# End of an expert stage: rooms of the second and third choice exchanged, an earlier fetch, and gate and residual of two token tiles on GpSimd

## Chip, cores and metric

One core of one Trainium2 chip runs the kernel. The metric is the device time of one execution in microseconds; the median of three runs stands for a kernel.

## What is computed

Two transformer blocks over 512 tokens of width 1024, in float32. The first ends with a mixture of 32 experts, of which each token takes four; the change lies where their outputs are joined and added to the residual:

```python
def moe_ffn(h, w_router, b_router, w1, b1, w2, b2):
    logits = xt @ w_router + b_router
    top_v, top_e = lax.top_k(logits, TOP_K)            # 4 of 32 experts
    weights = jax.nn.softmax(top_v, axis=-1)
    ...
        hcat = x_pad[tok] @ w1[e] + b1[e]
        act = x_glu * jax.nn.sigmoid(SWIGLU_ALPHA * x_glu) * (x_lin + 1.0)
        return act @ w2[e] + b2[e]
    ...
    out = jnp.sum(y[dest].reshape(T, TOP_K, D) * weights[..., None], axis=1)

# first block:   x = x + g_f * moe_ffn(h, ...)
# second block:  h = rms_norm(x) ...  (its first step needs x of all tokens)
```

## The kernel before

The kernel is one long program in stages; within a stage each engine has its own instruction list, ordered by semaphore waits written out by hand, and a barrier of all engines ends the stage. Tokens lie on 128 partitions in four tiles (TT = 4) of 1024 values each.

**The expert pass (`experts_pass`, line 2238).** Experts run one after another, 0 to 31. GpSimd gathers an expert's token rows from DRAM (`gather`, line 2378), TensorE multiplies upward and downward against weights that ScalarE rounds and VectorE splits into two parts (lines 2510 and 2588), ScalarE reads the output out of PSUM (line 2526), and GpSimd scatters its rows to `y_rows` in DRAM (`scatter`, line 2386), counted in `y_stored[0]` for even and `y_stored[1]` for odd experts. The weight rooms are slots of a ring; `halves_used` counts the weight halves that TensorE has done with, 12 for each expert, and reaches 12 E - 4 when the last expert's upward groups are done. A second pass for overfull experts is skipped here; each engine reads a count for that (line 2291) and branches.

**The rows come back.** A token's four choices are sorted by expert number, so the first is known after expert 28, the second after 29, the third after 30 and the last after 31. `y_rows` has a token's choices in neighbouring rows; one load brings the rows of one choice for one tile, 512 KB. SP's list (lines 2719 to 2742), in order: the first choice's four loads; a wait for `halves_used` (2731), for expert 29 (2732) and for expert 30 (2733); the loads of the second and of the third choice; the first weight tile of the next block; a wait for the last weights and for expert 31 (2738); the last choice's four loads, each with a semaphore of its own; the second weight tile. Rooms (`y_of`, line 2689): the first choice lands in `xn_tok`, which becomes the running sum `total`; the second in ring slots 2 and 3, free when the last upward group is done; the third in `x_rows` (the room of the gathered rows) and a part of `hfT`; the last in ring slots 8 and 9.

**VectorE's list (lines 2786 to 2817).** It scales the first choice with its weights (line 2789), adds the second and third times theirs (line 2794), tile by tile. For tile 0 it then multiplies by the gate g_f (2796) and adds x (2798) while the last choice is awaited, so that behind its rows two operations are left: last times weight times gate (2803), and the sum (2805). Tiles 1 to 3 take three each behind the last rows: add the weighted last (2807), times gate (2809), plus x (2811). Each finished tile gives `x_ready` to ScalarE, which squares and sums it (2770) and takes the root (2772); VectorE inverts the root (`invert`, line 2782) one tile later, and ScalarE scales the rows (2763). The last tile's rows VectorE scales itself (2817), and before that it splits a weight slot (2815). `dve.drain()` stands between operations where one reads what the other wrote. GpSimd has nothing to do after the last scatter.

Of the kernel before, what the change touches and what calls it, by code (L numbers as in the profile page):

```python
# [27 lines left out]
ALU = mybir.AluOpType  # L28
# [4 lines left out]
TT = T // P  # L33
D = 1024
# [277 lines left out]
def build(nc, a, out):  # L312
    ctx = ExitStack()
    with ctx:
# [7 lines left out]
        x_tok, x_part = twin(nc, ctx, "x_tok", [P, TT, D])  # L322
        xn_tok, xn_part = twin(nc, ctx, "xn_tok", [P, TT, D])
# [95 lines left out]
        gate_rows = sb(first_block, "gate_rows", [P, 2, D])  # L419
# [1557 lines left out]
        soft = sb(moe, "soft", [P, TT, TOPK])  # L1977
# [260 lines left out]
        def experts_pass(rounds, prefetched, sems, joined, routed=None):  # L2238
# [345 lines left out]
            def on_vector(dve):  # L2584
# [101 lines left out]
        rooms = lambda n: ring.buf[:, n:n + 2, :].rearrange("p s n -> p (s n)").rearrange("p (t d) -> p t d", t=TT)  # L2686
        tiles_of = lambda x: [x[:, t, :] for t in range(TT)]
        turned_room = hfT[:, 0:4, :].rearrange("p k n -> p (k n)")
        y_of = [tiles_of(xn_tok), tiles_of(rooms(2)),
                [x_rows[:, 0, :], x_rows[:, 1, :], turned_room[:, 0:D], turned_room[:, D:2 * D]], tiles_of(rooms(8))]  # L2690
        junk = rooms(10)
        pass_sems = ["hot_ready", "table_ready", "table_read", "x_turned", "xg_rounded", "xg_ready", "up_read",
                     "glu_ready", "act_ready", "hidden_ready", "turned", "hid_rounded", "hid_ready", "y_read", "y_free",
# [4 lines left out]
                      "weights_ready", "weights_turned", "tables_made", "rows_cleared", "bias_made", "parts_rounded", "parts_ready"]  # L2698
        with stage(*pass_sems, *[f"tiles_loaded{n}" for n in range(8)], *[f"late_{n}" for n in pass_sems], *[f"late_tiles_loaded{n}" for n in range(8)],
                   *NORM, *route_sems, "joined", "first_rows", "second_rows", "third_rows", *[f"last_rows{t}" for t in range(TT)], "x_ready", "tiles_loaded",  # L2700
                   "next_loaded", "unit_rounded", "rooted", "inverted") as (
                block, *sems):
            n = len(pass_sems)
            of_route = 2 * n + 16 + len(NORM)
            routing = sems[of_route:of_route + len(route_sems)]
            joined, first_rows, second_rows, third_rows, *last_rows, x_ready, tiles_loaded, next_loaded, unit_rounded, rooted, inverted = \
                sems[of_route + len(route_sems):]
            of_router, in_pass = route(sems[2 * n + 16:of_route], *routing)
            tables_made, rows_cleared, h_ready, h_stored, parts_ready = (routing[route_sems.index(n)] for n in ("tables_made", "rows_cleared", "h_ready", "h_stored", "parts_ready"))
            of_pass = experts_pass(0, True, sems[0:n + 8], joined, (tables_made, rows_cleared, h_ready, h_stored, parts_ready, in_pass))  # L2710
            of_rounds = experts_pass(T // P - 1, False, sems[n + 8:2 * n + 16], joined)
            halves_used = sems[n - 1]

            @block.sync
            def _(sp):
                of_router[0](sp, of_pass[6])
                of_pass[0](sp)
                of_rounds[0](sp)
                rows_of = lambda j: y_rows[:, :].rearrange("(t p j) d -> j p t d", p=P, j=TOPK)[j]
                sp.wait_ge(y_stored[0], 16 * (E // 2 - 1))  # L2720
                sp.wait_ge(y_stored[1], 16 * (E // 2 - 2))
                def load_rows(j, landed):
                    for t in range(TT):
                        sp.dma_start(y_of[j][t], rows_of(j)[:, t, :]).then_inc(landed, 16)

                def load_tile(u):
                    tile, dims = first_tiles[u]
                    sp.dma_start(ring.view(ring.buf, u, dims), tile).then_inc(next_loaded if u else tiles_loaded, 16)

                load_rows(0, first_rows)  # L2730
                sp.wait_ge(halves_used, 12 * E - 4)
                sp.wait_ge(y_stored[1], 16 * (E // 2 - 1))
                sp.wait_ge(y_stored[0], 16 * (E // 2))
                load_rows(1, second_rows)
                load_rows(2, third_rows)
                load_tile(0)
                sp.wait_ge(halves_used, 12 * E)
                sp.wait_ge(y_stored[1], 16 * (E // 2))
                for t in range(TT):
                    sp.dma_start(y_of[3][t], rows_of(3)[:, t, :]).then_inc(last_rows[t], 16)  # L2740
                load_tile(1)
                sp.wait_ge(next_loaded, 16)

            @block.gpsimd
            def _(pool):
                of_router[1](pool)
                of_pass[1](pool)
                of_rounds[1](pool)

            @block.tensor  # L2750
            def _(pe):
                of_router[2](pe)
                of_pass[2](pe)
                of_rounds[2](pe)

            @block.scalar
            def _(act):
                of_router[3](act, of_pass[5])
                of_pass[3](act)
                of_rounds[3](act)  # L2760
                def scale_rows(t):
                    act.wait_ge(inverted, t + 1)
                    nc.scalar.activation(xn_tok[:, t, :], x_tok[:, t, :], ACT.Identity, scale=small[:, 8 + t:9 + t], bias=0.0)

                act.wait_ge(halves_used, 12 * E)
                act.wait_ge(tiles_loaded, 16)
                nc.scalar.activation(ring.part[:, 4, :], ring.buf[:, 0, :], ACT.Copy).then_inc(unit_rounded, 1)
                for t in range(TT):
                    act.wait_ge(x_ready, t + 1)
                    nc.scalar.activation(junk[:, t, :], x_tok[:, t, :], ACT.Square, accum_out=small[:, 8 + t:9 + t])  # L2770
                    act.drain()
                    nc.scalar.activation(small[:, 12 + t:13 + t], small[:, 8 + t:9 + t], ACT.Sqrt, scale=1.0 / D, bias=col("eps")).then_inc(rooted, 1)
                    if t:
                        scale_rows(t - 1)

            @block.vector
            def _(dve):
                of_router[4](dve)
                of_pass[4](dve)
                of_rounds[4](dve)  # L2780
                def invert(t):
                    dve.wait_ge(rooted, t + 1)
                    nc.vector.reciprocal(small[:, 8 + t:9 + t], small[:, 12 + t:13 + t])
                    dve.drain().then_inc(inverted, 1)

                total, gate = xn_tok, gate_rows[:, 1, :]
                dve.wait_ge(first_rows, 16 * TT)
                for t in range(TT):
                    nc.vector.tensor_scalar(total[:, t, :], total[:, t, :], soft[:, t, 0:1], None, ALU.mult)
                for j, rows in ((1, second_rows), (2, third_rows)):  # L2790
                    dve.wait_ge(rows, 16 * TT)
                    dve.drain()
                    for t in range(TT):
                        nc.vector.scalar_tensor_tensor(total[:, t, :], y_of[j][t], soft[:, t, j:j + 1], total[:, t, :], ALU.mult, ALU.add)
                dve.drain()
                nc.vector.tensor_tensor(total[:, 0, :], total[:, 0, :], gate, ALU.mult)
                dve.drain()
                nc.vector.tensor_tensor(total[:, 0, :], total[:, 0, :], x_tok[:, 0, :], ALU.add)
                for t in range(TT):
                    last, weight = y_of[3][t], soft[:, t, 3:4]  # L2800
                    dve.wait_ge(last_rows[t], 16)
                    if t == 0:
                        nc.vector.scalar_tensor_tensor(last, last, weight, gate, ALU.mult, ALU.mult)
                        dve.drain()
                        nc.vector.tensor_tensor(x_tok[:, t, :], total[:, t, :], last, ALU.add).then_inc(x_ready, 1)
                    else:
                        nc.vector.scalar_tensor_tensor(total[:, t, :], last, weight, total[:, t, :], ALU.mult, ALU.add)
                        dve.drain()
                        nc.vector.tensor_tensor(total[:, t, :], total[:, t, :], gate, ALU.mult)
                        dve.drain()  # L2810
                        nc.vector.tensor_tensor(x_tok[:, t, :], x_tok[:, t, :], total[:, t, :], ALU.add).then_inc(x_ready, 1)
                    if t:
                        invert(t - 1)
                dve.wait_ge(unit_rounded, 1)
                nc.vector.tensor_tensor(ring.part[:, 0, :], ring.buf[:, 0, :], ring.part[:, 4, :], ALU.subtract)
                invert(TT - 1)
                nc.vector.tensor_scalar(xn_tok[:, TT - 1, :], x_tok[:, TT - 1, :], small[:, 7 + TT:8 + TT], None, ALU.mult)
# [935 lines left out]
```

## Time and profile before

| | us |
|---|---|
| median of 3 runs | 3019.85 |
| lowest and highest run | 3017.11 and 3027.15 |
| the profiled execution, its time | 3020.64 |
| its span, first to last instruction | 3018.8 |

The profile is one execution. Times are counted from the start of the span. PE is TensorE's matmuls, DVE VectorE, ACT ScalarE, POOL GpSimd; SPq is SP's queue of DMA issues, and an engine's name with q its sequencer. L2794 is line 2794 of the kernel before. A busy time of an engine that nobody waits for costs nothing; what counts at a place is the wait that ends last there.

### The profile page before, as it was taken

The page shows a single profiled execution, that of the slowest core. Times are in us where ns is not written, and L with a number is a line of the kernel's source. Part 1 is how long each engine was busy: PE and PEld are TensorE (multiplying, and loading weights), DVE is VectorE, ACT ScalarE, POOL GpSimd, SP SyncE. Part 2 cuts the span into 40 slices and gives each one's busy share as a digit, 9 for nine tenths or more (in the row PEclk, how much of TensorE's full clock was granted, in tenths as well). Part 3 has the DMA queues.
Part 4 walks back from the last instruction along what each step waited for, and adds up shares of the span by engine and source line. Part 5 has one row for each costly group of instructions (what it writes and reads, how often), then busy time and mean ns, then how long its engine had stood idle before and what let it go on. Part 6 is the DMA issues. An engine that isn't in the chain of part 4 may idle for free. (4 is left out here: it accounts for less than half of the span.)

```text
span 3018.8 us, 46496 instructions
## 1 busy us (share of the span) xinstructions
PE 2844.4 (94%) x18244; PEld 2291.2 (76%) x18244; DVE 2120.7 (70%) x2193; ACT 1601.0 (53%) x1776; POOL 275.5 (9%) x234
## 2 busy tenths in 40 slices
PE   5999999789999999999999959799899999899999
PEld 4677777578888888888888848688677887678887
DVE  6577753579999999999999985566465455466642
ACT  3556533367777777777777744222355453333331
POOL 0111010001111111111111000444000000000000
PEclk9999999889999999999999979999899999999999
DMA  6433343369999999999999962000222222323321
GB/s 244 127 103 99 105 146 112 143 257 364 370 363 364 372 366 371 366 371 363 362 360 361 363 249 93 29 4 4 82 67 73 70 82 84 112 80 88 98 98 70
DMA packets 220826, 591.51 MB, mean 196 GB/s; under 512 B 18200, under 2 KB 125720, under 8 KB 186880
## 3 DMA queue, kind: packets, MB, share of 16 engines
q1 hardware_dynamic: 205936, 555.16, 51.0%
q0 software_dynamic: 14592, 33.60, 3.2%
q8 instruction: 110, 1.80, 0.2%
q10 hardware_dynamic: 144, 0.59, 0.1%
q14 instruction: 44, 0.36, 0.0%
HBM read 582.96 MB, written 23.10 MB: 201 GB/s over the span
## 5 line engine op out<-in xcount | busy, mean ns | idle before, releaser
L2588 DVE TENSOR_TENSOR weight_ring_part<-weight_ring,weight_ring_part 128x2048 fp32r<-128x2048 f32 x380 | 853.3, 2284 | 45.0 <-ACT weight_ring_part L2510 42.5
L2510 ACT ACTIVATE weight_ring_part<-weight_ring 128x2048 fp32r<-128x2048 f32 x380 | 720.8, 1919 | 220.0 <-PE ps L196 220.0
L192 PE MATMUL ps<-weight_ring_part,hfT_part 128*128 128x512 f32 x1536 | 613.6, 399 | 2.5 <-DVE hfT_part L2633 2.1
L195 PE MATMUL ps<-weight_ring_part,hfT_part 128*128 128x512 f32 x1536 | 607.1, 395 | 0.0
L196 PE MATMUL ps<-weight_ring_part,hfT_part 128*128 128x512 f32 x1536 | 607.1, 395 | 0.0
L196 PE MATMUL ps<-weight_ring_part 128*128 128x512 f32 x1456 | 575.5, 395 | 0.0
L296 DVE TENSOR_TENSOR weight_ring_part<-weight_ring,weight_ring_part 128x2048 fp32r<-128x2048 f32 x110 | 250.8, 2280 | 167.5 <-ACT weight_ring_part L293 165.3
L192 PE MATMUL ps<-h1T_hi,weight_ring_part 128*128 128x512 f32 x872 | 356.5, 409 | 3.1 <-DVE weight_ring_part L296 1.7
L192 PEld LDWEIGHTS ps<-weight_ring_part,hfT_part 128*128 128x128 f32 x1536 | 290.2, 189 | 76.0 <-issue 7.8
L195 PE MATMUL ps<-h1T_hi,weight_ring_part 128*128 128x512 f32 x872 | 344.6, 395 | 0.0
L196 PEld LDWEIGHTS ps<-weight_ring_part,hfT_part 128*128 128x128 f32 x1536 | 290.1, 189 | 68.0
L195 PEld LDWEIGHTS ps<-weight_ring_part,hfT_part 128*128 128x128 f32 x1536 | 290.4, 189 | 65.0
L196 PEld LDWEIGHTS ps<-weight_ring_part 128*128 128x128 f32 x1456 | 273.9, 188 | 67.5
L293 ACT ACTIVATE weight_ring_part<-weight_ring 128x2048 fp32r<-128x2048 f32 x110 | 209.0, 1900 | 56.8 <-PE ps L196 26.0
L192 PEld LDWEIGHTS ps<-h1T_hi,weight_ring_part 128*128 128x128 f32 x872 | 164.4, 189 | 46.7 <-issue 7.5
L195 PEld LDWEIGHTS ps<-h1T_hi,weight_ring_part 128*128 128x128 f32 x872 | 164.3, 188 | 34.7
L192 PE MATMUL ps<-hT_hi,weight_ring_part 128*128 128x512 f32 x408 | 170.6, 418 | 2.5 <-PEq L348 1.9
L2386 POOL DMA_INDIRECT y_rows<-expert_out,y_row_of_slot x32 | 71.6, 2238 | 1001.2 <-ACT expert_out L2526 1001.2
L195 PE MATMUL ps<-hT_hi,weight_ring_part 128*128 128x512 f32 x408 | 161.7, 396 | 0.0
L3655 ACT ACTIVATE weight_ring<-ps 128x512 f32<-128x512 f32 x44 | 26.4, 600 | 156.6 <-PE ps L196 156.5
L192 PE MATMUL ps<-weight_ring_part 128*128 128x512 f32 x272 | 107.1, 394 | 0.0
L192 PEld LDWEIGHTS ps<-hT_hi,weight_ring_part 128*128 128x128 f32 x408 | 77.2, 189 | 25.4 <-issue 8.1
(508 smaller groups left out, 3794.4 us busy)
## 6 DMA issues: line engine op xcount, KB each, us to landing
weight_ring<-in_w SPq DMA_DIRECT2D x384, 1024.0 KB, 6.9
weight_ring<-in_w_in SPq DMA_DIRECT2D x58, 1024.0 KB, 5.4
weight_ring<-in_w_ffn_up SPq DMA_DIRECT2D x44, 512.0 KB, 4.7
weight_ring<-in_w_ffn_down SPq DMA_DIRECT2D x11, 1024.0 KB, 4.9
mod_tile<-in_w_ada POOLq DMA_DIRECT2D x36, 256.0 KB, 3.2
weight_ring<-in_w_ada SPq DMA_DIRECT2D x8, 1024.0 KB, 13.0
gate_rows<-in_w_ada POOLq DMA_DIRECT2D x28, 256.0 KB, 3.2
weight_ring<-in_w_branch SPq DMA_DIRECT2D x6, 1024.0 KB, 5.2
```

The lines of the kernel that those rows point to most:

```text
L192: first = nc.tensor.matmul(out, x[0], y[0], start=start, stop=False)
L195: nc.tensor.matmul(out, x[1], y[0], start=False, stop=False)
L196: return nc.tensor.matmul(out, x[0], y[1], start=False, stop=stop)
L293: self.nc.scalar.activation(hi, full, ACT.Copy).then_inc(self.rounded, 1)
L296: self.nc.vector.tensor_tensor(lo, full, hi, ALU.subtract).then_inc(self.split, 1)
L2386: nc.gpsimd.indirect_dma_start(y_rows, bass.IndirectOffsetOnAxis(y_at[:, e:e + 1], 0), y_out[:, e % 2, :], None, bounds_check=TOPK * T - 1 ...
L2510: nc.scalar.activation(hi_half(h), full_half(h), ACT.Copy).then_inc(w_rounded, 1)
L2588: nc.vector.tensor_tensor(lo_half(h), full_half(h), hi_half(h), ALU.subtract).then_inc(w_split, 1)
L3655: nc.scalar.activation(raw2[:, j % 4, m, 1:1 + T], ps[:, n % 8, :], ACT.Copy).then_inc(raw_ready, 1)
```

## The change

The second choice takes the room of the third (`x_rows` and the part of `hfT`), the third that of the second. SP issues the second choice's loads ahead of the wait for expert 30. VectorE takes the tiles of each choice in the order 2, 3, 0, 1 and signals each tile of the third choice (`thirds_added`). GpSimd, after its last scatter, multiplies tiles 2 and 3 by the gate and adds x (`gated`); VectorE does the same for tiles 0 and 1 ahead of the last rows. Behind the last rows all four tiles then have two operations each; for tiles 2 and 3 VectorE waits for GpSimd ahead of the second.

```diff
-        y_of = [tiles_of(xn_tok), tiles_of(rooms(2)),
-                [x_rows[:, 0, :], x_rows[:, 1, :], turned_room[:, 0:D], turned_room[:, D:2 * D]], tiles_of(rooms(8))]
+        y_of = [tiles_of(xn_tok), [x_rows[:, 0, :], x_rows[:, 1, :], turned_room[:, 0:D], turned_room[:, D:2 * D]],
+                tiles_of(rooms(2)), tiles_of(rooms(8))]
...
                 sp.wait_ge(y_stored[1], 16 * (E // 2 - 1))
+                load_rows(1, second_rows)
                 sp.wait_ge(y_stored[0], 16 * (E // 2))
-                load_rows(1, second_rows)
                 load_rows(2, third_rows)
...
                 of_rounds[1](pool)
+                for t in range(2, TT):
+                    pool.wait_ge(thirds_added, t + 1)
+                    nc.gpsimd.tensor_tensor(xn_tok[:, t, :], xn_tok[:, t, :], gate_rows[:, 1, :], ALU.mult)
+                    pool.drain()
+                    nc.gpsimd.tensor_tensor(xn_tok[:, t, :], xn_tok[:, t, :], x_tok[:, t, :], ALU.add).then_inc(gated, 1)
...
-                    for t in range(TT):
-                        nc.vector.scalar_tensor_tensor(total[:, t, :], y_of[j][t], soft[:, t, j:j + 1], total[:, t, :], ALU.mult, ALU.add)
+                    for t in (2, 3, 0, 1):
+                        done = nc.vector.scalar_tensor_tensor(total[:, t, :], y_of[j][t], soft[:, t, j:j + 1], total[:, t, :], ALU.mult, ALU.add)
+                        if j == 2:
+                            done.then_inc(thirds_added, 3 if t == 2 else 1)
                 dve.drain()
-                nc.vector.tensor_tensor(total[:, 0, :], total[:, 0, :], gate, ALU.mult)
+                for t in range(2):
+                    nc.vector.tensor_tensor(total[:, t, :], total[:, t, :], gate, ALU.mult)
+                    dve.drain()
+                    nc.vector.tensor_tensor(total[:, t, :], total[:, t, :], x_tok[:, t, :], ALU.add)
                 dve.drain()
-                nc.vector.tensor_tensor(total[:, 0, :], total[:, 0, :], x_tok[:, 0, :], ALU.add)
                 for t in range(TT):
                     last, weight = y_of[3][t], soft[:, t, 3:4]
                     dve.wait_ge(last_rows[t], 16)
-                    if t == 0:
-                        nc.vector.scalar_tensor_tensor(last, last, weight, gate, ALU.mult, ALU.mult)
-                        dve.drain()
-                        nc.vector.tensor_tensor(x_tok[:, t, :], total[:, t, :], last, ALU.add).then_inc(x_ready, 1)
-                    else:
-                        nc.vector.scalar_tensor_tensor(total[:, t, :], last, weight, total[:, t, :], ALU.mult, ALU.add)
-                        dve.drain()
-                        nc.vector.tensor_tensor(total[:, t, :], total[:, t, :], gate, ALU.mult)
-                        dve.drain()
-                        nc.vector.tensor_tensor(x_tok[:, t, :], x_tok[:, t, :], total[:, t, :], ALU.add).then_inc(x_ready, 1)
+                    nc.vector.scalar_tensor_tensor(last, last, weight, gate, ALU.mult, ALU.mult)
+                    dve.drain()
+                    if t >= 2:
+                        dve.wait_ge(gated, t - 1)
+                    nc.vector.tensor_tensor(x_tok[:, t, :], total[:, t, :], last, ALU.add).then_inc(x_ready, 1)
                     if t:
                         invert(t - 1)
```

## Rows read from the trace of the kernel before

**Rows 1.** The page's first part: engine, busy us, share of span, instructions.

```profile
PE 2844.4 (94%) x18244; PEld 2291.2 (76%) x18244; DVE 2120.7 (70%) x2193; ACT 1601.0 (53%) x1776; POOL 275.5 (9%) x234
```

**Rows 2.** Table by stretches: length, engines' busy us, TensorE's clock, DMA share, GB/s.

```profile
1758.00:1761.00 3.00, 1.18 (x5) 1.01 (x6) 1.53 (x3) 3.00 (x4) 0.97 (x1) 1.00 0.11 30
...
1773.00:1776.00 3.00, 0.00 (x0) 0.00 (x0) 2.02 (x2) 0.00 (x0) 1.52 (x1) 0.94 1.04 392
```

**Rows 3.** VectorE in time order: start, us, operation, [idle before it, releaser].

```profile
1760.76 4.49 DVE L2588 TENSOR_TENSOR weight_ring_part<-weight_ring,weight_ring_part 128x2048 fp32r<-128x2048 f32 x2 [1.00 <-ACT weight_ring_part L2510]
1765.17 2.74 DVE L2789 TENSOR_SCALAR xn_tok<-xn_tok,soft 128x1024 f32<-128x1024 f32 x4
1770.14 4.87 DVE L2794 SCALAR_TENSOR_TENSOR xn_tok<-weight_ring,soft,xn_tok 128x1024 f32<-128x1024 f32 x4 [2.24 <-DMA weight_ring<-y_rows]
1776.67 2.48 DVE L2794 SCALAR_TENSOR_TENSOR xn_tok<-gathered_rows,soft,xn_tok 128x1024 f32<-128x1024 f32 x2 [1.65 <-DMA hfT<-y_rows]
...
1781.62 1.22 DVE L2796 TENSOR_TENSOR xn_tok<-xn_tok,gate_rows 128x1024 f32<-128x1024 f32 x1
...
1784.06 1.28 DVE L2803 SCALAR_TENSOR_TENSOR weight_ring<-weight_ring,soft,gate_rows 128x1024 f32<-128x1024 f32 x1
...
1786.56 1.28 DVE L2807 SCALAR_TENSOR_TENSOR xn_tok<-weight_ring,soft,xn_tok 128x1024 f32<-128x1024 f32 x1
...
1790.63 1.28 DVE L2807 SCALAR_TENSOR_TENSOR xn_tok<-weight_ring,soft,xn_tok 128x1024 f32<-128x1024 f32 x1
...
1798.51 0.15 DVE L2783 RECIPROCAL small<-small 128x1 f32<-128x1 f32 x1
```

**Rows 4.** ScalarE in time order: table load and root of tile 0.

```profile
1787.88 1.28 ACT L2772 ACT_TABLE_LOAD   x1
1789.18 0.29 ACT L2772 ACTIVATE small<-small,cols 128x1 f32<-128x1 f32 x1
```

**Rows 5.** SP's DMA issues in time order: start, us of issuing, line, transfer.

```profile
1747.56 1.95 SPq L2724 DMA_DIRECT2D xn_tok<-y_rows  x4
1761.59 1.74 SPq L2724 DMA_DIRECT2D weight_ring<-y_rows  x4
...
1779.62 1.75 SPq L2740 DMA_DIRECT2D weight_ring<-y_rows  x4
```

**Rows 6.** Waits of SP's queue, 1740 to 1830 us: total, times, longest.

```profile
SPq L2733 <- DMA y_rows<-expert_out,y_row_of_slot: 12.0, 1, 12.0
```

**Rows 7.** GpSimd in time order: the scatters of experts 30 and 31.

```profile
1758.73 0.97 POOL L2386 DMA_INDIRECT y_rows<-expert_out,y_row_of_slot  x1 [30.92 <-ACT expert_out L2526]
1773.14 1.52 POOL L2386 DMA_INDIRECT y_rows<-expert_out,y_row_of_slot  x1 [13.44 <-ACT expert_out L2526]
```

**Rows 8.** Line 2386, all 32 scatters: us from issue to landing.

```profile
DMA to landing us min/median/max: 2.8/7.6/11.7
```

**Rows 9.** Line 2291, GpSimd's queue: the last step before its branch.

```profile
L2291 POOLq SEQ_ASSERT  x1: 32/32/32, 1773.7 to 1773.7; - x1
```

**Rows 10.** GpSimd in time order, in a later stage, beside VectorE.

```profile
1931.83 3.04 POOL L3296 TENSOR_TENSOR weight_ring<-weight_ring,masks 128x512 f32<-128x512 f32 x2 [1.51 <-PE ps L3182]
...
2096.09 5.97 POOL L3309 TENSOR_TENSOR x_tok<-x_tok,cols 128x512 f32<-128x512 f32 x4
```

**Rows 11.** VectorE in time order, the same stretches.

```profile
1932.14 1.60 DVE L3390 TENSOR_TENSOR weight_ring<-masks,weight_ring 128x512 f32<-128x512 f32 x1
...
2097.58 3.33 DVE L3428 TENSOR_TENSOR dn_out<-dn_out,delta_more 64x512 f32<-64x512 f32 x2
```

**Rows 12.** Single lines: ns of one, min/median/max, first and last start, shape.

```profile
L3281 POOL TENSOR_TENSOR weight_ring<-masks,g_cum x8: 1031/1045/1048, 1914.8 to 2053.7; 128x512 f32<-128x512 f32 x8
...
L3296 POOL TENSOR_TENSOR weight_ring<-weight_ring,masks x40: 1267/1278/1740, 1922.3 to 2094.9; 128x512 f32<-128x512 f32 x40
...
L3390 DVE TENSOR_TENSOR weight_ring<-masks,weight_ring x8: 691/692/1602, 1924.7 to 2075.5; 128x512 f32<-128x512 f32 x8
...
L3428 DVE TENSOR_TENSOR dn_out<-dn_out,delta_more x8: 683/690/1696, 2097.6 to 2129.4; 64x512 f32<-64x512 f32 x8
```

More of the change, by code:

```diff
@@ L2700, in build @@
                    *NORM, *route_sems, "joined", "first_rows", "second_rows", "third_rows", *[f"last_rows{t}" for t in range(TT)], "x_ready", "tiles_loaded",
-                   "next_loaded", "unit_rounded", "rooted", "inverted") as (
+                   "next_loaded", "unit_rounded", "rooted", "inverted", "thirds_added", "gated") as (
                 block, *sems):
@@ L2705, in build @@
             routing = sems[of_route:of_route + len(route_sems)]
-            joined, first_rows, second_rows, third_rows, *last_rows, x_ready, tiles_loaded, next_loaded, unit_rounded, rooted, inverted = \
+            joined, first_rows, second_rows, third_rows, *last_rows, x_ready, tiles_loaded, next_loaded, unit_rounded, rooted, inverted, thirds_added, gated = \
                 sems[of_route + len(route_sems):]
```

## The prediction

> **What bounds the kernel now.** Over the whole span TensorE is busy 94% of the time [rows 1], but the change lies in one of the few stretches where it does nothing: the end of the expert stage. I read the table by stretches first. From 1773 us on TensorE has no matmul, while VectorE is busy [rows 2]; so here the end is set by VectorE. Then VectorE in order of time [rows 3]. Its last weight split begins at 1760.76 and runs straight into the first choice's four scalings at 1765.17. It sits idle 2.24 us for the second choice's rows (start 1770.14) and 1.65 us for the third's (start 1776.67); from 1781.62 there is no idle left, and it ends its last row tile at 1798.51. ScalarE follows each finished tile with the square and the root [rows 4], and the next stage begins after that. So what the change is worth is how far it moves that 1798.51.
>
> Why the rows come late is read from SP's own queue. First-choice loads go out at 1747.56 [rows 5]; SP is then ready for the second choice at 1749.6 but waits 12.0 us at line 2733 [rows 6], for the scatter of expert 30, which GpSimd issues at 1758.73 [rows 7]. At 1761.59 the second choice goes out in four loads, and the third directly behind it, from 1763.3 (1761.59 + 1.74) [rows 5]. Between 1758 and 1761 the DMA engines move 30 GB/s [rows 2]: the queue is empty while SP waits.
>
> **The change part by part.**
>
> *Second choice fetched earlier.* Its loads no longer stand behind line 2733; the other two conditions (all of the last expert's upward halves used, expert 29 scattered) held SP up for nothing, as its 12.0 us at line 2733 began where the first loads ended. So they issue at about 1749.6, behind 2 MB of the first choice. The room is exchanged because the old one is not needed: x_rows and the turned room are free once the last upward group is through. After the change the rows are there long before 1767.9, where VectorE ends the first choice (1765.17 + 2.74). Saving: the 2.24 us idle, less about 0.1 for the drain that it hid.
>
> *Third choice.* It waits for expert 30's scatter as before, but no longer behind the second's four issues. What is new: the second's 2 MB are now under way when that scatter is issued at 1758.73. Today it finds an empty queue and SP goes on 2.86 us later (1761.59). The last scatter, issued at 1773.14 into a queue still full of third rows and the first weight tile, lets SP go on at 1779.62, after 6.5 us; the median of all 32 scatters is 7.6 us and the worst 11.7 [rows 5, 7, 8]. The second's backlog should be gone at about 1762: 2 MB took at most 8.5 us from issue to VectorE's start (1761.59 to 1770.14), and their issue is 12 us earlier behind another 2 MB. I take the scatter landed at 1763.5, near its empty-queue end; the other end, the median, is 1766.3. Eight and a half us later the third rows are down: 1772.0, or 1774.8. VectorE wants them at 1772.9 (1767.9 + 4.87 + 0.1). Cost taken: nothing; bound: 1.9 us. The 1.65 us idle goes. VectorE would then end the third choice at 1777.8 instead of 1781.55.
>
> *Fewer operations after the last rows.* Today tile 0 has gate and x ahead of the last rows (1781.62 to 1784.06, 2.44 us) and two operations behind (1784.06 to 1786.56, 2.50 us); tiles 1 to 3 have three each behind, 4.07 us from one to the next (1786.56 to 1790.63), of which 0.28 is the reciprocal that goes between [rows 3]. After: two pairs ahead, 4.88 us and 0.1 for drains, and two operations for every tile. VectorE would come to the last rows at 1777.8 + 5.0 = 1782.8. Four tiles of 2.50 and two reciprocals of 0.28 bring it to 1793.4. One thing becomes late: the first root. Today it is done at 1789.47, 2.9 us after tile 0's sum (1786.6) and just before VectorE's reciprocal at 1790.35; ScalarE's table load is in it [rows 4]. With tiles 2.5 us apart VectorE waits some 0.4 us for it, once. So 1793.8 against 1798.51: **4.7 us earlier**, if GpSimd costs VectorE nothing.
>
> *The last rows themselves* come at or before today's time: the last scatter is issued at 1773.14 as before, now into a queue that is nearer empty. Tile 0's operation at 1784.06 had no idle before it, so its rows had landed 4.4 us after their issue at the latest. At worst VectorE would wait 1784.06 - 1782.8 = 1.2 us; below it has more cover than that.
>
> *Gate and x of tiles 2 and 3 on GpSimd.* Four operations of 128x1024 with two inputs from SBUF. The trace has none of that size. Its 128x512 ones take 1.045 us (line 3281, one input a repeated value) and 1.28 us (line 3296, both inputs rows) [rows 12]; twice that is 2.09 and 2.56 us. I take 2.4, nearer to line 3296. GpSimd's queue is past its branch at 1773.7 [rows 9] and its engine past the scatter at 1774.66 [rows 7]; tile 2's third sum is done at about 1774.3. So it starts at about 1774.7 and its ten us lie beside VectorE's busiest stretch. The new wait on VectorE (gated) has everything behind it, and ScalarE behind that; but the sums are needed at about 1789 and 1792 at the earliest, and GpSimd alone would have them at 1779.5 and 1784.3, so this wait costs nothing.
>
> What does cost is running beside each other. Where GpSimd's two operations of line 3296 start at 1931.83, VectorE's line 3390 (two SBUF inputs) starts at 1932.14 and takes 1.60 us instead of its median 0.69: it ends 0.69 after GpSimd's first operation ends (1933.11), within 0.06. The second of GpSimd's pair is stretched in turn: both together take 3.04, not 2.56. At 2096.09 four GpSimd operations run and VectorE's two of line 3428 take 3.33 us; without them one takes 0.69 and two overlap to about 1.3. So 2.0 us are lost to two GpSimd operations, 1.0 us for each of about 1.3 [rows 10 to 12]. They take turns, and VectorE loses GpSimd's time less 0.3 us.
>
> Here every VectorE operation from the third choice to the last row reads two rows from SBUF. So each of the four GpSimd operations should push VectorE back by 2.4 - 0.3 = 2.1 us: **8.4 us**. Bounds: 4 x (2.09 - 0.3) = 7.2, and 4 x 2.56 = 10.2 where nothing overlaps. Nothing is late enough to hide it. Doing the same two pairs itself, as for tiles 0 and 1, would take VectorE 4.9 us (2 x 2.44); handing them over costs it 8.4.
>
> The Trainium skill, page "SBUF — State Buffer", section "Who interferes with whom", states the rule behind this: a VectorE instruction with two SBUF inputs and a GpSimd instruction that reads SBUF exclude each other for the whole instruction. The rows agree, but for the 0.3 us; by the whole instruction the term would be 4 x 2.4 = 9.6 us and the sum 4.9 us slower. The page "GPSIMD Engine Reference", section "Performance versus the Vector engine", gives 4497 ns for 2048 elements; half of it, 2.25 us as an estimate, would give 4 x 1.95 = 7.8 and a sum 3.1 us slower.
>
> **The sum.** -4.7 + 8.4 = +3.7 us. The last tile ends at about 1802.2; what follows it (last reciprocal, turned rows, next stage) moves as a block. The profiled execution has a span of 3018.8 us and a time of 3020.64, so it would become 3024.3; it lies 0.8 above the median of three, 3019.85, on which I predict: 3023.6, rounded 3023.5.
>
> **The rivals.**
>
> *No mutual exclusion for these operations.* Lines 3390 and 3428 are plain two-tensor operations, and on other tiles. If neither kind here is held, the sum is -4.7: 3015.1. Against it speaks that both inputs come from SBUF all the same. If only the operations with a scalar and two tensors are free, GpSimd's first two pass beside the third choice, and the gate and x pairs lose about 1.6 + 2.1 + 2.1 = 5.8: +1.1, 3021.
>
> *Slower: the scatter of expert 30 is held up by the second choice's rows.* The place is SP's wait before the third rows. It costs nothing until the third rows land after 1772.9, that is a scatter landed after 1764.4; from there each us is a us. At the worst of the 32 scatters, 11.7 us, it lands at 1770.4, the rows at 1778.9, and VectorE sits idle 6.0 us: -4.7 + 6.0 + 8.4 = +9.7, 3029.5. For it: the last scatter's 6.5 us behind a full queue. Against: only 2 MB stand in the way and nothing follows them, while the median is from a stretch in which weights stream without end.
>
> *The change doesn't do what it says:* the second choice still goes out at 1761.6 for some condition that the trace does not show. Then the 3.75 us of idle stay: +7.5, 3027.3. Against it: SP's wait of 12.0 us stands at line 2733 alone.
>
> **How the numbers follow.** A measurement of this kernel can tell about 0.3%, 9.1 us, from no change. Forecast (exclusion on all of them, +2.5 to +7.4 with the third rows' 1.9): 0.74. Exclusion for part of them: 0.07. None: 0.10. Scatter held up: 0.05. Second choice not early: 0.04. The range leaves out none and held-up: from +1.1 less the 2.7 by which the lowest run before lies under its median, about 3017, to +7.5 and some room, 3028. Faster by 0.3% needs 3010.8, beyond every case: 0.02. Slower needs 3028.9: 0.06. The rest, 0.92, is within.
>
> **What will show it.** Right: no idle on VectorE between 1765 and 1773; third choice begun near 1773; GpSimd's four operations between about 1775 and 1789; VectorE's operations there about 3.3 us apart instead of 1.2; last reciprocals near 1802. Wrong: VectorE's operations beside GpSimd keep 1.2 to 1.3 us (then 4.7 us faster), GpSimd's take under 1.5 us, or the third rows land after 1773.

## The result: 0.2% slower, inside the range

The changed kernel has a median of 3025.54 us over 20 runs, against 3018.22 us of the kernel before over 20 runs beside it. The ratio is 1.002 with a 95% interval of 1.0013 to 1.0027, so 6.0 us (3.9 to 8.1) slower; the two medians lie 7.3 us apart, inside that interval. The forecast was 3.7 us slower, 3023.5 us in a range of 3017 to 3028, with a chance of 0.92 that no difference beyond 0.3% shows.

In the profile, the length that the change can move is VectorE's chain, from the first scaling of the first choice to the third reciprocal, which stands right behind the last tile's sum (both instructions exist in every kernel here). It was 33.34 us, 1765.17 to 1798.51 [rows 3]; now it is 40.04.

VectorE of the changed kernel in order of time (start, us, operation, idle before it and its releaser):

```profile
1764.66 2.74 DVE L2794 TENSOR_SCALAR xn_tok<-xn_tok,soft 128x1024 f32<-128x1024 f32 x4
...
1769.88 2.47 DVE L2799 SCALAR_TENSOR_TENSOR xn_tok<-gathered_rows,soft,xn_tok 128x1024 f32<-128x1024 f32 x2
1775.71 6.96 DVE L2799 SCALAR_TENSOR_TENSOR xn_tok<-weight_ring,soft,xn_tok 128x1024 f32<-128x1024 f32 x4 [3.36 <-DMA weight_ring<-y_rows]
...
1785.21 1.22 DVE L2804 TENSOR_TENSOR xn_tok<-xn_tok,gate_rows 128x1024 f32<-128x1024 f32 x1
1786.51 3.21 DVE L2806 TENSOR_TENSOR xn_tok<-xn_tok,x_tok 128x1024 f32<-128x1024 f32 x1
1789.79 3.21 DVE L2811 SCALAR_TENSOR_TENSOR weight_ring<-weight_ring,soft,gate_rows 128x1024 f32<-128x1024 f32 x1
1793.07 3.21 DVE L2815 TENSOR_TENSOR x_tok<-xn_tok,weight_ring 128x1024 f32<-128x1024 f32 x1
1796.20 1.27 DVE L2811 SCALAR_TENSOR_TENSOR weight_ring<-weight_ring,soft,gate_rows 128x1024 f32<-128x1024 f32 x1
...
1804.70 0.16 DVE L2788 RECIPROCAL small<-small 128x1 f32<-128x1 f32 x1
```

GpSimd of the changed kernel, the same view:

```profile
1758.21 0.97 POOL L2386 DMA_INDIRECT y_rows<-expert_out,y_row_of_slot  x1 [30.92 <-ACT expert_out L2526]
...
1777.66 2.74 POOL L2751 TENSOR_TENSOR xn_tok<-xn_tok,gate_rows 128x1024 f32<-128x1024 f32 x1 [4.09 <-DVE xn_tok L2799]
1785.80 2.83 POOL L2753 TENSOR_TENSOR xn_tok<-xn_tok,x_tok 128x1024 f32<-128x1024 f32 x1 [5.40 <-issue]
1788.59 3.32 POOL L2751 TENSOR_TENSOR xn_tok<-xn_tok,gate_rows 128x1024 f32<-128x1024 f32 x1
1792.06 3.14 POOL L2753 TENSOR_TENSOR xn_tok<-xn_tok,x_tok 128x1024 f32<-128x1024 f32 x1
```

Three things are to be seen. The second choice no longer makes VectorE wait: it goes straight on. The third still does, 3.36 us, so of 3.89 us idle [rows 3] 0.5 are saved. And the third choice's four sums take 6.96 us instead of 4.87, and three later operations 3.21 instead of 1.23 to 1.28: each of these four places lies beside one of GpSimd's operations, and between 1780.4 and 1785.8, where GpSimd does nothing, VectorE is at 1.22 again. That is 2.09 + 1.98 + 1.93 + 1.98 = 8.0 us. The three single ones end 1.1 us behind GpSimd's operation (1786.51 + 3.21 = 1789.72 against 1785.80 + 2.83 = 1788.63), so nearly all of the 1.2 to 1.3 us that it takes alone lies behind GpSimd's.

SP's queue of the changed kernel, issues and then waits (total, times, longest):

```profile
1747.04 1.78 SPq L2724 DMA_DIRECT2D xn_tok<-y_rows  x4
1756.35 0.80 SPq L2724 DMA_DIRECT2D gathered_rows<-y_rows  x2
...
1765.91 1.75 SPq L2724 DMA_DIRECT2D weight_ring<-y_rows  x4
```

```profile
SPq L2724 <- DMA y_rows<-expert_out,y_row_of_slot: 7.8, 1, 7.8
SPq L2724 <- PE ps L196: 7.4, 1, 7.4
```

The second choice goes out at 1756.35, not at 1749.6: SP waited 7.4 us for TensorE. Expert 30's scatter, issued at 1758.21, lets SP go on at 1765.91, after 7.7 us; it was 2.86 [rows 5, 7]. While it is under way the DMA engines move 318 GB/s, where it was 30 [rows 2] (the same table of the changed kernel):

```profile
1758.00:1761.00 3.00, 1.70 (x7) 1.43 (x8) 2.00 (x3) 3.00 (x3) 0.97 (x1) 1.00 0.95 318
```

### The profile page after: what moved, and what is told of

Read it like the earlier page. It is cut to its first block and busy times, and to the rows that moved or that the text cites. A ratio compares the mean times of both kernels' runs of the same rounds, so it can differ in the third digit from the quotient of the medians.

```text
span 3021.8 us, 46500 instructions
## 1 busy us (share of the span) xinstructions
PE 2842.8 (94%) x18244; PEld 2288.2 (76%) x18244; DVE 2128.7 (70%) x2192; ACT 1600.5 (53%) x1776; POOL 287.8 (10%) x238
```

## Experiments

Each kernel is told by its chain, read from the same two instructions, and by its time against the kernel before on the same chip. "Wait" is VectorE's idle time for the third choice's rows; the kernel before and gpsimd_only wait another 2.24 and 2.35 us for the second's. Chain and wait come from one profiled execution of each kernel.

| kernel | first scaling | third reciprocal | chain | wait | ratio (95%) |
|---|---|---|---|---|---|
| before | 1765.17 | 1798.51 | 33.34 | 1.65 | |
| whole change | 1764.66 | 1804.70 | 40.04 | 3.36 | 1.002 (1.0013 to 1.0027) |
| fetch_only | 1765.75 | 1798.43 | 32.68 | 2.75 | 0.9992 (0.9982 to 1.0002) |
| gpsimd_only | 1767.13 | 1807.46 | 40.33 | 1.40 | 1.002 (1.0009 to 1.0031) |
| no_gpsimd_work | 1763.42 | 1794.99 | 31.57 | 2.88 | 1.0001 (0.9992 to 1.001) |
| gpsimd_writes_only | 1765.71 | 1797.44 | 31.73 | 3.04 | one run |
| gpsimd_one_input | 1766.03 | 1799.95 | 33.92 | 2.88 | one run |
| gpsimd_no_drain | 1767.42 | 1807.58 | 40.16 | 3.33 | one run |
| earlier_second | 1770.53 | 1801.45 | 30.92 | 0 | 0.9995 (0.9985 to 1.0004) |
| earlier_second_again | 1763.66 | 1794.68 | 31.02 | 1.14 | 0.9998 (0.9986 to 1.0009) |
| earlier_second_gpsimd | 1767.35 | 1803.67 | 36.32 | 0 | 1.0012 (1.0003 to 1.0022) |
| earlier_second_last_first | 1763.77 | 1795.27 | 31.50 | 0.61 | 1.0 (0.9989 to 1.0011) |

**The two halves apart.** fetch_only is the kernel before with the change's rooms and fetch order:

```diff
-        y_of = [tiles_of(xn_tok), tiles_of(rooms(2)), [x_rows..., turned_room...], tiles_of(rooms(8))]
+        y_of = [tiles_of(xn_tok), [x_rows..., turned_room...], tiles_of(rooms(2)), tiles_of(rooms(8))]
...
+                load_rows(1, second_rows)
                 sp.wait_ge(y_stored[0], 16 * (E // 2))
-                load_rows(1, second_rows)
```

> Rooms exchanged and the second choice fetched ahead of the wait for expert 30; VectorE's arithmetic as before, nothing on GpSimd. Measure: VectorE's chain from the first scaling of the first choice to the third reciprocal, 33.34 us before (1765.17 to 1798.51) and 40.04 us after the whole change (1764.66 to 1804.70). Theory (the fetch starts only at 1756 because the condition on the used halves is met when expert 30's downward half is done, and its 2 MB then hold up expert 30's scatter): third rows as late as after the whole change, chain 32.8 us, time 0.5 us under the kernel before, not to be told from it. Rival (the rows came late because of the work on GpSimd): no idle for the third rows, chain 29.6 us, time 3.7 us lower.

gpsimd_only is the whole change with these lines put back as they were before.

> The new arithmetic with gate and x of two tiles on GpSimd, but rooms and fetch order of before. Theory (a GpSimd operation that reads SBUF shuts out VectorE's operations with two SBUF inputs, 2.0 us for each of four): four VectorE operations of 3.2 to 3.4 us, chain 33.34 - 1.0 + 8.0 = 40.3 us, time 7 us over the kernel before. Rival (the whole change is slow because of the fetch order): chain 32.4 us, time 1 us lower.

VectorE of fetch_only, the third choice:

```profile
1776.20 4.87 DVE L2794 SCALAR_TENSOR_TENSOR xn_tok<-weight_ring,soft,xn_tok 128x1024 f32<-128x1024 f32 x4 [2.75 <-DMA weight_ring<-y_rows]
```

fetch_only has a chain of 32.68 us and stands idle 2.75 us for the third rows, with nothing on GpSimd: the theory. It also waits 0.32 us for the last rows. The slowness is all in the other half: 40.33 us, forecast 40.3, where the stretched places are again four. Two of them in gpsimd_only, VectorE in order of time:

```profile
1780.88 4.56 DVE L2799 SCALAR_TENSOR_TENSOR xn_tok<-gathered_rows,soft,xn_tok 128x1024 f32<-128x1024 f32 x2
...
1789.28 3.20 DVE L2806 TENSOR_TENSOR xn_tok<-xn_tok,x_tok 128x1024 f32<-128x1024 f32 x1
```

**GpSimd's operations taken out.**

```diff
                     pool.wait_ge(thirds_added, t + 1)
-                    nc.gpsimd.tensor_tensor(xn_tok[:, t, :], xn_tok[:, t, :], gate_rows[:, 1, :], ALU.mult)
-                    pool.drain()
-                    nc.gpsimd.tensor_tensor(xn_tok[:, t, :], xn_tok[:, t, :], x_tok[:, t, :], ALU.add).then_inc(gated, 1)
+                    pool.nop().then_inc(gated, 1)
```

> The whole change with GpSimd's four operations taken out; gate and x of tiles 2 and 3 are left out of the result, the waits stay. Theory: every VectorE operation at 1.2 to 1.3 us, chain 40.04 - 8.0 = 32.0 us, time 1.3 us under the kernel before and 8 us under the whole change. Rival (the loss lies in the wait for GpSimd or in late rows): chain stays above 38 us.

```profile
1773.98 4.87 DVE L2797 SCALAR_TENSOR_TENSOR xn_tok<-weight_ring,soft,xn_tok 128x1024 f32<-128x1024 f32 x4 [2.88 <-DMA weight_ring<-y_rows]
```

The chain falls by 8.47 us, of which 0.48 is the shorter wait for the third rows: 8.0 us for four operations. The rows, the order of the tiles and the waits are the same, so these 8.0 are the price of GpSimd's work beside VectorE's. It also shows what the change could bring at most as it stands: even with that work gone, its chain is only 1.8 us shorter than before, and its time can't be told from that of the kernel before (1.0001).

**What of GpSimd's work does it.** In gpsimd_writes_only the four operations only write; in gpsimd_one_input they read one input. In both a drain also follows each pair:

```diff
-                    nc.gpsimd.tensor_tensor(xn_tok[:, t, :], xn_tok[:, t, :], gate_rows[:, 1, :], ALU.mult)
+                    nc.gpsimd.memset(hfT[:, 4:8, :], 0.0)
```

> The whole change, but GpSimd's four operations write a constant to a spare room (128x2048, which took 1.81 us in the trace before) and read nothing; gate and x of tiles 2 and 3 are left out of the result. Theory (what shuts VectorE out is GpSimd's reading): every VectorE operation beside them at 1.2 to 1.3 us, chain as without GpSimd's work, 31.6 us. Rival (any GpSimd operation on SBUF shuts it out): four VectorE operations of about 2.7 us, chain 37 us.

```diff
-                    nc.gpsimd.tensor_tensor(xn_tok[:, t, :], xn_tok[:, t, :], gate_rows[:, 1, :], ALU.mult)
+                    nc.gpsimd.tensor_scalar(spare_rows, gate_rows[:, 1, :], 1.0, None, ALU.mult)
```

(and the same in place of each add, in both kernels; `spare_rows` is `hfT[:, 4:6, :]`)

> The whole change, but GpSimd's four operations read one input (the gate rows) times a constant and write a spare room, 128x1024; gate and x of tiles 2 and 3 are left out of the result. Theory (reading shuts VectorE out for as long as GpSimd's operation lasts): four VectorE operations longer by GpSimd's time less 0.7 us, the relation that the whole change shows (2.74 us and 2.0). Rival (only two inputs on GpSimd's side do it): VectorE at 1.2 to 1.3 us, chain 31.6 us.

gpsimd_writes_only, VectorE and then GpSimd:

```profile
1776.43 4.87 DVE L2800 SCALAR_TENSOR_TENSOR xn_tok<-weight_ring,soft,xn_tok 128x1024 f32<-128x1024 f32 x4 [3.04 <-DMA weight_ring<-y_rows]
```

```profile
1778.87 1.80 POOL L2751 MEMSET hfT<- 128x2048 f32 x1 [4.20 <-issue]
1786.05 1.80 POOL L2753 MEMSET hfT<- 128x2048 f32 x1 [5.38 <-issue]
```

gpsimd_one_input, the same views:

```profile
1776.60 5.65 DVE L2801 SCALAR_TENSOR_TENSOR xn_tok<-weight_ring,soft,xn_tok 128x1024 f32<-128x1024 f32 x4 [2.88 <-DMA weight_ring<-y_rows]
...
1788.73 1.90 DVE L2817 TENSOR_TENSOR x_tok<-xn_tok,weight_ring 128x1024 f32<-128x1024 f32 x1
1790.56 1.27 DVE L2813 SCALAR_TENSOR_TENSOR weight_ring<-weight_ring,soft,gate_rows 128x1024 f32<-128x1024 f32 x1
```

```profile
1788.33 2.96 POOL L2754 TENSOR_SCALAR hfT<-gate_rows 128x1024 f32<-128x1024 f32 x1 [5.42 <-issue]
```

Writing alone costs VectorE nothing: 4.87 us for four sums, as without any company. One input costs 0.78 us once and 0.67 three times, 2.8 in all (the chain shows 2.35 of it; 0.37 is the wait for the first root, which falls away). That is neither theory: I had put it at GpSimd's time less 0.7, 2.3 us for an operation of 3 us. VectorE's operation also ends ahead of GpSimd's here (1790.63 against 1791.29), and the next runs beside it at 1.27 us. So the length of GpSimd's operation alone does not set the price: 2.0 us beside two inputs in 2.74 to 3.3 us, 0.7 beside one in 3.0 to 3.6, nothing beside none in 1.8. These are three kinds of instruction, though, and the second and third write another tile; that the number of inputs decides, and not the kind, fits them but is not shown by itself.

**The pause on GpSimd.**

```diff
-                    nc.gpsimd.tensor_tensor(xn_tok[:, t, :], xn_tok[:, t, :], gate_rows[:, 1, :], ALU.mult)
-                    pool.drain()
+                    nc.gpsimd.tensor_tensor(xn_tok[:, t, :], xn_tok[:, t, :], gate_rows[:, 1, :], ALU.mult).then_inc(times_gate, 1)
+                    pool.wait_ge(times_gate, t - 1)
```

> The whole change with GpSimd's drain between multiply and add replaced by a semaphore that the multiply signals. In the whole change 5.4 us pass between the first multiply and the first add, and none between the second pair. Theory (the pause belongs to GpSimd's first operation of that kind after the scatters, not to the drain): the first add again starts about 5.4 us after the first multiply ends. Rival (the drain costs it): the add follows within 0.3 us. Under both the chain stays at 40 us, for the pause is not waited for.

GpSimd without the drain:

```profile
1780.36 2.78 POOL L2751 TENSOR_TENSOR xn_tok<-xn_tok,gate_rows 128x1024 f32<-128x1024 f32 x1 [3.97 <-DVE xn_tok L2799]
1783.22 3.20 POOL L2753 TENSOR_TENSOR xn_tok<-xn_tok,x_tok 128x1024 f32<-128x1024 f32 x1
```

The rival holds: the add follows after 0.1 us, so the 5.4 us were the first drain's. The chain is 40.16 us all the same; the four collisions only come earlier. The pause cost the changed kernel nothing.

**The fetch as the forecast had it.** The rooms x_rows and hfT need only that the last expert's inputs are turned, not that weight halves are used:

```diff
                 load_rows(0, first_rows)
-                sp.wait_ge(halves_used, 12 * E - 4)
+                sp.wait_ge(sems[pass_sems.index("x_turned")], E + 2)
                 sp.wait_ge(y_stored[1], 16 * (E // 2 - 1))
                 load_rows(1, second_rows)
+                sp.wait_ge(halves_used, 12 * E - 4)
                 sp.wait_ge(y_stored[0], 16 * (E // 2))
                 load_rows(2, third_rows)
```

With the arithmetic of before this is earlier_second, with the change's arithmetic earlier_second_gpsimd.

> Arithmetic of the kernel before, rooms exchanged, but the second choice's loads wait for the turned inputs of the last expert, not for the used halves. Theory: they issue at about 1749, right behind the first choice's, are done by about 1761, expert 30's scatter lands by 1763.5, the third rows by 1772, VectorE's two idle stretches of 3.9 us are gone: chain 29.7 us, time 3.7 us under the kernel before. Rival (any second load ahead of the scatter holds it up as it did in the whole change, 7.7 us): VectorE idle 3 us for the third rows, chain 32.8 us, time 0.5 us lower.

> The whole change with the second choice's loads behind the turned inputs of the last expert instead of the used halves, so that its fetch works as the blind forecast had it. Theory (the two terms add up): no idle on VectorE up to the last rows, chain 29.7 - 1.0 + 8.0 = 36.7 us, time 3.4 us over the kernel before, as the blind forecast of 3.7. Rival (GpSimd's operations cost less where no load runs beside them): chain under 34 us.

SP and VectorE of earlier_second:

```profile
1752.92 2.09 SPq L2724 DMA_DIRECT2D xn_tok<-y_rows  x4
1755.12 0.91 SPq L2724 DMA_DIRECT2D gathered_rows<-y_rows  x2
...
1769.51 1.79 SPq L2724 DMA_DIRECT2D weight_ring<-y_rows  x4
```

```profile
1778.30 4.87 DVE L2795 SCALAR_TENSOR_TENSOR xn_tok<-weight_ring,soft,xn_tok 128x1024 f32<-128x1024 f32 x4
...
1787.00 1.28 DVE L2804 SCALAR_TENSOR_TENSOR weight_ring<-weight_ring,soft,gate_rows 128x1024 f32<-128x1024 f32 x1 [1.23 <-DMA weight_ring<-y_rows]
```

The second choice now goes out right behind the first, and the third choice begins without a wait. Expert 30's scatter (issued at 1764.09 here) lets SP go on after 5.4 us instead of 7.7. What is late next are the last rows, 1.23 us, so the chain is 30.92 and not 29.7. Run again, it was 31.02, with 1.14 us of wait for the third rows and 0.26 for the last. With GpSimd's arithmetic on top the chain is 36.32 us, 3.0 longer than before, and the time 3.6 us longer (1.0012); the expectation said 36.7 and 3.4, the prediction's sum 3.7. Its four stretched operations lose 8.0 us again, so the rival falls. The forecast's sum thus comes out near for the kernel that it described; the changed kernel is another one, for its fetch starts later.

**Whether the first weight tile holds up the last scatter.** load_tile(0) moved behind the last choice's loads, ScalarE's rounding of it ahead of the last tile's square:

> earlier_second, with the next block's first weight tile loaded behind the last choice's rows instead of ahead of expert 31's scatter, and ScalarE's rounding of it ahead of the last tile's square. In earlier_second VectorE sat idle 1.23 us for the last rows, whose scatter took 4.5 us until SP went on. Theory (the weight tile stands in that scatter's way): SP goes on after 3.5 us, the idle shrinks to 0.2, chain 30.92 - 1.0 = 29.9 us, time 4 us under the kernel before. Rival (the tile then comes too late for ScalarE, or its rounding delays the last root): chain 29.9 us but the stage's end no earlier than in earlier_second, or the idle stays.

> earlier_second once more, beside the variant above and on the same chip. Theory: chain 30.9 us as in its first run (33.34 before), time 2.4 us, 0.08%, under the kernel before; at the bound of what the runs can tell.

```profile
1771.74 0.96 POOL L2386 DMA_INDIRECT y_rows<-expert_out,y_row_of_slot  x1 [13.44 <-ACT expert_out L2526]
```

```profile
1776.65 1.74 SPq L2740 DMA_DIRECT2D weight_ring<-y_rows  x4
```

GpSimd and SP of earlier_second_last_first: SP goes on 4.9 us after the scatter's issue, against 4.4 (1771.63 to 1776.00) in earlier_second_again. The theory falls; the tile is not what the scatter waits for. Neither kernel is measurably faster than the one before. The 2.3 us that earlier_second takes from the chain are 0.08%, inside its intervals of about 0.1% either way: that they reach the time is not shown.

## Right and wrong, point by point

*GpSimd and VectorE shut each other out:* right in place, and near in size: forecast 2.1 us for each of four, 8.4; measured 8.0. The row that it hung on was VectorE's 1.60 us instead of 0.69 beside GpSimd [rows 11, 12]. The nearness is in part luck, for two misses offset each other. GpSimd's duration was 2.4 us in the text and 2.58 to 2.88 for the first operation in the four kernels that have it; and VectorE lost that time less 0.6 to 0.8 us (2.74 and 2.09 in the whole change), not less 0.3. The rival of no exclusion falls with all of gpsimd_only's four stretched places, operations with a scalar and plain ones alike (3.2 us both).

*Fewer operations after the last rows, one late root:* right. The forecast took 0.95 us for it, of 4.7 with the idle times. no_gpsimd_work against fetch_only, without the latter's 0.32 us for the last rows and with the third's waits equal, gives 0.9. The wait for the first root is 0.36 us, forecast 0.4.

*Second choice fetched at 1749.6:* wrong. This is the step that failed. The text said that the two other conditions "held SP up for nothing", as 12.0 us stood at line 2733 alone [rows 6]. But a stretch of idle time with several waits in it is put down to the one that ends last. The wait for 12 E - 4 used halves lay inside those 12 us. It is met when the last upward group and expert 30's downward one are both through, and not, as the description of the kernel before has it, with the upward groups: the halves are counted in the order of TensorE's work, and the last four before the final expert's downward ones are expert 30's. TensorE's list in the kernel before, the last matmul of that downward group and the transposes behind it:

```profile
1756.43 0.40 PE L196 MATMUL ps<-weight_ring_part,hfT_part 128*128 128x512 f32 x1
1756.67 1.04 PE L2497 MATMUL ps<-const,lin 128*128 128x128 f32 x8
```

So there the condition was met at 1756.8, out of sight behind the later one. In the changed kernel the same matmul ends at 1756.31 and SP issues at 1756.35. The change took away the last wait in line, and the one before it came to light: 7.4 us.

*Scatter of expert 30 at +4.8 us, third rows in time:* wrong for the changed kernel, and a part of the rival "slower" came in. With its 2 MB issued at 1756 to 1758 instead of 1749, they were in full flow when the scatter was issued at 1758.21: 7.7 us, nearly the median of all scatters [rows 8], and 3.36 us of wait. A second size was off, too: from SP's issue of the third choice to VectorE's first sum it took 9.8 us (1765.91 to 1775.71), and 9.25 to 9.8 in every kernel where VectorE waits for the third rows and the second choice isn't issued with them; the text had 8.5. The scatter's 2.9 us and the rows' 1.3, less the 0.9 of slack that the text had left, are 3.3; that is also why the wait is longer than the bound of 1.9, which had the scatter's time right. Why the rows take longer is open. The idle term was 0.5 us instead of 3.75. Where the fetch does start right behind the first choice's, the scatter took 4.9 to 5.5 us (1757.22 to 1762.71 in earlier_second_again) against the 4.8 of the text, and VectorE waits 0 to 1.1 us.

*The sum:* -0.5 - 0.9 + 8.0 = +6.6, measured 6.70 on the chain; the text had -3.75 - 0.95 + 8.4 = +3.7. The time's 6.0 (3.9 to 8.1) holds the first, and not quite the second. The range held because the bound for late third rows, 1.9 us, and the rival of a fetch that isn't early, +7.5, were in it: it was wide enough for a fetch that worked otherwise than the forecast had it, and that the result lies inside does not speak for that step. (Its lower end, by the terms that the text gives, is 3018.2 and not 3017; nothing hangs on it here.)

*The 5.4 us pause of GpSimd* was in no part of the forecast. It stayed without price, as the sums of tiles 2 and 3 were needed later still.

*Profile and time:* between the two profiled executions the spans differ by 3.0 us, the chains by 6.7. The later part of the program varies by that much from one execution to the next: from the storing of x_mid to its reading back, which no kernel here changes, the twelve profiles take 775.4 to 781.9 us (775.4 after the change, 779.3 before). So one pair of profiles can't tell 3 us of time; the chain can, and the time is read from the many runs. What varies there was not looked into.

## What to carry to other kernels

Work handed to an idle engine is free only if the two don't hold each other up; here four operations that would have taken VectorE 4.9 us cost it 8.0. Look in the trace for the few places where both already run side by side and compare the slow instructions there with their median. When a change removes the wait that a stretch of idle time is put down to, go through every other wait in that stretch, in the code, and ask when each is met, for the profile names only the last. A load brought forward meets other transfers. Expert 30's scatter let SP go on after 2.7 and 2.9 us in the two kernels with nothing issued ahead of it, and after 7.4 to 7.7 in the six that issue 2 MB just before: it had been quick because the queue was empty.

## What the runs showed of the hardware

What GpSimd takes from VectorE's operations with two inputs from SBUF, here 128x1024: 2.0 us for a GpSimd operation with two inputs, 0.7 for one with one input, 0 for one that only writes. The Trainium skill's page "SBUF — State Buffer", section "Who interferes with whom", has such a VectorE instruction contend with a GpSimd instruction that reads SBUF and not with one that only writes it. The runs agree: VectorE's four sums took 4.87 us beside an operation that only writes, 5.65 beside one with one input and 6.96 beside one with two. Its section "SBUF: two separate sides" has the later of the two blocked for the whole instruction. With two inputs the trace agrees, for VectorE's operation ends 1.1 us behind GpSimd's; with one it differs, for VectorE's operation ended 0.7 us ahead of GpSimd's and lost only 0.7.

The first drain on GpSimd behind the scatters took 5.4 us beyond the operation that it waited for, in each of the five kernels that have it (5.38 to 5.42), whether multiply, scaling or constant went before; the second took under 0.2 us more, and a semaphore in its place 0.1. Why is left open.
